# Attention steps of a two-block network: projections two steps ahead of the rotation products, output tiles over more steps

## The edit

- The tile of head 1's keys is projected ahead of step 0, and the halves of the tiles of heads 2 and 3 take steps 0 to 7.
- ScalarE copies a tile two steps ahead of its rotation product, by a function of its own (`copy_at`). `rope_at` is as before.
- Projected tiles of the steps go to bank 7, and rotation products to bank 6 (the last to bank 7).
- The `outs` tiles begin in step 8. Steps 8, 9, 12, 15 and 19 hold a whole tile (four k-slices), steps 10, 11, 13, 14, 16 and 17 half a tile. VectorE's additions move with `OUT_AT`.

```diff
-OUT_AT = (10, 11, 12, 13, 14, 15, 17, 19)
+OUT_AT = (8, 9, 11, 12, 14, 15, 17, 19)
+OUT_STEPS = {8: (0, 0, 4), 9: (1, 0, 4), 10: (2, 0, 2), 11: (2, 2, 4), 12: (3, 0, 4), 13: (4, 0, 2), 14: (4, 2, 4),
+             15: (5, 0, 2), 16: (6, 0, 2), 17: (6, 2, 4), 19: (7, 0, 4)}
 def tile_at(n):
-    return (1 + (n + 2) // 4, (n // 2 + 1) % 2, n % 2) if 0 <= n < 10 else None
+    return (2 + n // 4, n // 2 % 2, n % 2) if 0 <= n < 8 else None
+def copy_at(n):
+    return (1 + (n + 2) // 4, (n // 2 + 1) % 2) if n % 2 == 0 and n <= 8 else None
...
         for g in range(HT):
             b.take(("mix", l, g), 2 + g)
-        qk(1, 0)
+        qk(1, 0, 6)
+        qk(1, 1, 7)
         for n in range(ATT_STEPS):
...
-                b.take(("rope", "qk"[turned[1]], l, turned[0]), 6 + turned[1])
+                b.take(("rope", "qk"[turned[1]], l, turned[0]), 7 if n == 10 else 6)
...
-                qk(*tile[0:2])
+                qk(*tile[0:2], 7)
             if n in OUT_AT:
                 m = OUT_AT.index(n)
-                out("outs", m, 6 + m % 2)
+                out("outs", m, 7 - m if m < 2 else 6 + m % 2)
...
                 sgu_hi(0)
+                ensure(gqk + 3 + LOOK)
                 sgu_hi(1)
-                ensure(gqk + 3 + LOOK)
+                qk_out(1, 0)
+                ensure(gqk + 4 + LOOK)
                 for n in range(ATT_STEPS):
-                    if (turned := rope_at(n)) is not None:
-                        qk_out(*turned)
+                    if (copied := copy_at(n)) is not None:
+                        qk_out(*copied)
...
-                    if n in OUT_AT:
-                        ensure(STR["outs", l].g0 + OUT_AT.index(n) // 2 + 1 + LOOK)
+                    if n in OUT_STEPS:
+                        ensure(STR["outs", l].g0 + OUT_STEPS[n][0] // 2 + 1 + LOOK)
...
                 project(1, 0)
+                project(1, 1)
...
                     if n == 15:
-                        out_tile("outs", OUT_AT.index(n), x_hi, x_lo, range(2, HT))
-                    elif n in OUT_AT[:-2]:
-                        if n == OUT_AT[0]:
-                            pe.wait_ge(lo_ready, SPL["sgu", l] + HT)
-                        out_tile("outs", OUT_AT.index(n), x_hi, x_lo)
-                    if n in (16, 17):
-                        out_tile("outs", DT - 2, x_hi, x_lo, range(2 * (n - 16), 2 * (n - 16) + 2))
+                        out_tile("outs", 5, x_hi, x_lo, range(2, HT))
+                    elif n in OUT_STEPS and n != OUT_AT[-1]:
+                        m, k0, k1 = OUT_STEPS[n]
+                        out_tile("outs", m, x_hi, x_lo, range(k0, k1))
```

More of the change, by code:

```diff
@@ L329, in bank_plan, with qk @@
             b.take(("va", l, t), t, st["va", l].g0 + 3)
-        def qk(t, j):
-            b.take(("qk"[j], l, t), 6 + j, st["qk", l, t // 2].g0 + 2 * (t % 2) + j)
+        def qk(t, j, bank):
+            b.take(("qk"[j], l, t), bank, st["qk", l, t // 2].g0 + 2 * (t % 2) + j)
         def out(name, m, bank):
             b.take((name, l, m), bank, st[name, l].g0 + m // 2 if m % 2 else None)
-        qk(0, 0)
-        qk(0, 1)
+        qk(0, 0, 6)
+        qk(0, 1, 7)
         b.take(("rope", "q", l, 0), 6)
@@ L2733, in _ @@
                         out_tile("outs", DT - 1, x_hi, x_lo)
+                    if n == OUT_AT[0]:
+                        pe.wait_ge(lo_ready, SPL["sgu", l] + HT)
                     if n in (7, 11, 15):
@@ L2738, in _ @@
                     if n == 15:
-                        out_tile("outs", OUT_AT.index(n), x_hi, x_lo, range(0, 2))
+                        out_tile("outs", 5, x_hi, x_lo, range(0, 2))
                     if n in (15, 16, 17):
```

## The program it belongs to

```python
def first_block(x, positions, ...):
    h = x
    for l in range(DEPTH):                                   # DEPTH = 2
        n = rmsnorm(h, attn_norm[l])
        u, v_sgu, q, k, v_att = jnp.split(n @ w_in[l], ...)  # five parts of 512 columns
        u, v_sgu = jax.nn.gelu(u), jax.nn.gelu(v_sgu)
        y_sgu = sgu_mixer(u, v_sgu, ...)                     # the gated half
        y_att = diff_attention(q, k, v_att, positions, ...)  # 4 heads, rotary q and k, causal
        h = h + jnp.concatenate([y_sgu, y_att], -1) @ w_out[l]
        h = h + conv_ffn(rmsnorm(h, ffn_norm[l]), ...)
    return rmsnorm(h, final_norm)

# in diff_attention, for each block of 128 queries and each head:
#   q, k = apply_partial_rope(q), apply_partial_rope(k)
#   p = softmax(mask(q @ k^T * scale))          two score maps per head
#   attn = p[:, :, 0] - lam * p[:, :, 1]
#   o = attn @ v;  then rmsnorm(o, subln_g) * (1 - lambda_init)
```

## Baseline

| what | value |
|---|---|
| median of 3 runs | 1814.86 us (1813.71 to 1814.91) |
| span of the profiled execution | 1809.1 us |
| PE busy | 1770.8 us, 98% |
| DVE busy | 1123.6 us, 62% |
| ACT busy | 780.7 us, 43% |
| POOL busy | 987.3 us, 55% |
| granted TensorE clock in the attention steps of layer 0 | 1.00 |
| steps 2, 3, 4 of layer 0 (112.69 to 118.00, to 122.50, to 128.55): DVE busy | 5.10 of 5.31, 4.29 of 4.50, 5.56 of 6.05 us |
| 12 matmuls of an output tile in step 13 of layer 0, up to the transposition behind them | 171.15 to 174.00 us |
| addition of an output tile to `h` on VectorE | 0.69 us |

### Its profile

The page is one execution under the profiler, slowest core; times in us unless marked ns, Lnnn a source line. Parts: engine busy times, 40 slices in busy tenths (PEclk is TensorE's granted clock), DMA queues, the critical chain, the costliest instruction groups (busy, mean ns, idle before and its releaser), DMA issues. The chain is left out here.

```text
span 1809.1 us, 26088 instructions
## 1 busy us (share of the span) xinstructions
PE 1770.8 (98%) x9009; PEld 1440.2 (80%) x9009; DVE 1123.6 (62%) x1862; ACT 780.7 (43%) x1270; POOL 987.3 (55%) x1228
## 2 busy tenths in 40 slices
PE   8999999999999999999999999999999989999998
PEld 6867888888888886788888888877666778899886
DVE  4777656566656338756666655654486567666665
ACT  5434543333334334443333333456576664333332
POOL 6543445555465543255465564447311558888885
PEclk9999999999999999999999999999999999999999
DMA  7221224443423221122443332413201112223321
GB/s 255 94 94 47 82 75 158 151 147 120 151 93 117 93 93 48 47 105 105 151 162 123 134 125 93 140 50 109 101 2 48 47 47 94 93 95 115 117 94 47
DMA packets 102183, 183.73 MB, mean 102 GB/s; under 512 B 6810, under 2 KB 66892, under 8 KB 100044
## 3 DMA queue, kind: packets, MB, share of 16 engines
q1 hardware_dynamic: 101916, 182.46, 28.7%
q10 hardware_dynamic: 176, 0.07, 0.0%
HBM read 180.42 MB, written 2.10 MB: 101 GB/s over the span
## 5 line engine op out<-in xcount | busy, mean ns | idle before, releaser
L979 POOL TENSOR_TENSOR w_lo<-raw,w_hi 128x256 fp32r<-128x256 f32 (+1 forms) x1124 | 909.8, 843 | 796.6 <-ACT w_hi L1048 793.0
L2460 PE MATMUL ps<-n_hi,w_hi 128*128 128x512 f32 (+1 forms) x1320 | 509.0, 386 | 3.9 <-ACT zc L1351 1.8
L2462 PE MATMUL ps<-n_hi,w_lo 128*128 128x512 f32 (+1 forms) x1320 | 499.7, 379 | 0.0
L2461 PE MATMUL ps<-n_lo,w_hi 128*128 128x512 f32 (+1 forms) x1320 | 499.1, 378 | 0.0
L1048 ACT ACTIVATE w_hi<-raw 128x1024 fp32r<-128x1024 f32 (+2 forms) x331 | 307.7, 937 | 353.1 <-PE ps L2462 235.9
L2460 PEld LDWEIGHTS ps<-n_hi,w_hi 128*128 128x128 f32 x1320 | 248.1, 188 | 54.2 <-issue 7.2
L2461 PEld LDWEIGHTS ps<-n_lo,w_hi 128*128 128x128 f32 x1320 | 248.3, 188 | 47.3 <-issue 2.6
L2462 PEld LDWEIGHTS ps<-n_hi,w_lo 128*128 128x128 f32 x1320 | 247.9, 188 | 47.7
L2004 DVE TENSOR_TENSOR ps<-ps,sq 128x512 f32<-128x512 f32 x88 | 61.3, 699 | 181.3 <-PE ps L2462 178.9
L2460 PE MATMUL ps<-x_hi,w_hi 128*128 128x512 f32 x416 | 167.2, 402 | 0.1
L2462 PE MATMUL ps<-x_hi,w_lo 128*128 128x512 f32 x416 | 162.2, 390 | 0.0
(11 more groups left out here) (357 smaller groups left out, 2639.5 us busy)
## 6 DMA issues: line engine op xcount, KB each, us to landing
raw<-in_w_up SPq DMA_DIRECT2D x44, 1024.0 KB, 6.6
raw<-in_w_ff SPq DMA_DIRECT2D x32, 1024.0 KB, 6.5
raw<-in_w_in SPq DMA_DIRECT2D x26, 1024.0 KB, 6.1
zb<-in_ada_w SPq DMA_DIRECT2D x16, 1536.0 KB, 8.2
raw<-in_w_down SPq DMA_DIRECT2D x44, 512.0 KB, 4.2
raw<-in_w_out SPq DMA_DIRECT2D x12, 1024.0 KB, 6.5
raw<-in_w_in SPq DMA_DIRECT2D x4, 512.0 KB, 8.1
za<-in_x SPq DMA_DIRECT2D x4, 512.0 KB, 6.0
```

Source lines behind the costliest of these rows:

```text
L979: last = pool.tensor_tensor(part[0], part[1], part[2], ALU.subtract)
L2460: pe.matmul(out, l_hi, r_hi, start=start, stop=False)
L2461: pe.matmul(out, l_hi, r_lo, start=False, stop=False)
L2462: return pe.matmul(out, l_lo, r_hi, start=False, stop=stop)
```

## Timing with the edit

The kernel needs nearly the same time, 0.31% more.

The changed kernel takes 1820.28 us in the median of 6 runs (1818.80 to 1822.51), the kernel before 1814.88 us beside it (1813.71 to 1815.80). The ratio is 1.0031, with a 95% interval of 1.0021 to 1.0041: slower by 5.6 us by the ratio (the medians themselves differ by 5.4 us), and by 3.8 to 7.4 us at the ends of the interval.

What follows compares the result with a forecast made beforehand. TensorE almost always busy, VectorE's chains closing steps: of 5.5 us moved, 2.1 return and 3.4 are lost, less 0.4 gained, 3.0 a layer, 6.0 for two, 5.5 taken: 1820.4 us, 8 in 10 between 1814.5 and 1823.5.

Steps and rivals of the forecast that it cites:

- The early waits: First block's attention steps: waits of 0.36, 0.49 and perhaps 0.88 us removed in each layer, only 0.4 us counted as gained.
- the third wait: The 0.88 us ahead of an attention product: time saved at the second wait mostly turns into a longer one here.
- Steps 10, 11 and 13: Half tiles of about 1.4 us: in 10 and 11 about 0.7 of 2.8 us comes back, in 13 the half returns.
- Step 14: Its half tile, about 1.4 us, is lost: step 15's transposition already waits 0.34 us for VectorE's copy.

## Afterwards

### Why the prediction was right

The forecast was 1820.4 us, and 1820.28 us were measured. Its sum for a layer: 5.5 us of products moved ahead of the attention steps, of which 2.1 us come back in the lighter steps 10 to 14, less 0.4 us gained by shorter early waits, so 3.0 us lost; of the 6.0 us for both layers it took 5.5.

**The main cause.** The change moves 24 matmuls, 5.44 us a layer, to a place ahead of the attention steps where VectorE has nothing to do, and the lighter steps 10 and 11 and the early step 4 cannot run as fast as TensorE alone would, because VectorE's chains end them. Of the 5.44 us, 2.1 us a layer were lost, 4.2 us in both. Direct evidence: with six matmuls (1.38 us) added in step 11 of the changed kernel, that step stayed at 6.59 us, and the ratio to the kernel before was 1.0029 against 1.0031. With two of VectorE's operations of step 10 left out, step 11 fell to 5.64 us and the ratio to 1.0018, while the same cut in the kernel before gained nothing (1.0008, 0.9998 to 1.0018). With the output tiles left in their old steps and only the projections moved ahead, the ratio was 1.0039, and at the full clock the attention steps of a layer were 1.6 us longer, so most of the loss does not come from the spreading of the tiles.

**The early waits.** It was said that only 0.4 us a layer of the three early waits would be gained, because VectorE was busy for 5.10 of 5.31 us there and the third wait would grow. Right: 0.36 and 0.49 us vanished, 0.88 us became 1.54, and steps 0 to 4 together are 0.4 us shorter. The third wait is for a copy by ScalarE that stands behind exponentials, and these wait for VectorE's maxima; with 3.5 us of VectorE's work moved ahead of the steps the wait was 0.51 us.

**Steps 10, 11 and 13.** Forecast for steps 10 and 11: 0.7 of 2.8 us come back. The forecast followed VectorE from the masked maxima with which it begins step 10 to its copy of a finished head's sums out of bank 4 of PSUM, which the transposition of step 11 waits for, and only one addition leaves this chain. The mechanism was right, and 0.4 us came back. The chain from the first maximum of step 10 to that copy went from 9.56 us (155.34 to 164.90) to 9.15 us (160.81 to 169.96). An addition of 0.69 us occupies VectorE for 0.60 us when the next operation follows at once, and small operations grew by 0.2 us. The half tile of step 13 came back whole, as forecast: 4.73 us became 3.33.

**Step 14: the term that was mis-sized.** The forecast counted its half tile (six matmuls, 1.4 us) as lost, since the transposition of step 15 waits for VectorE's copy out of bank 4 already. It came back: step 14 is 1.35 us shorter, and the wait is 0.36 us against 0.34. VectorE's chain from the maximum of step 14 to that copy became 1.5 us shorter by itself, from 7.85 us (175.62 to 183.47) to 6.34 us (179.64 to 185.98). With this half tile, 3.1 us came back in steps 10 to 14 where the forecast had 2.1. VectorE's first maximum of step 14 and two of its operations on probabilities there, before:

```profile
175.62 0.56 DVE L1919 CUSTOM_DVE_ANT_0 zy<-ps,const 128x384 f32<-128x384 f32 x1 [0.73 <-PE ps L2718]
...
177.71 0.91 DVE L1938 TENSOR_SCALAR zy<-zy,small 128x256 f32<-128x256 f32 x1
178.65 0.84 DVE L1939 SCALAR_TENSOR_TENSOR zy<-zy,small 128x256 f32<-128x256 f32 x1
```

and changed:

```profile
179.64 0.56 DVE L1929 CUSTOM_DVE_ANT_0 zy<-ps,const 128x384 f32<-128x384 f32 x1
...
181.13 0.34 DVE L1948 TENSOR_SCALAR zy<-zy,small 128x256 f32<-128x256 f32 x1
181.51 0.48 DVE L1949 SCALAR_TENSOR_TENSOR zy<-zy,small 128x256 f32<-128x256 f32 x1
```

GpSimd's work on a low part of the weights ran at these times, before and changed:

```profile
176.33 2.88 POOL L979 TENSOR_TENSOR w_lo<-raw,w_hi 128x256 fp32r<-128x256 f32 x4 [5.77 <-ACT w_hi L1048]
```

```profile
176.56 2.79 POOL L987 TENSOR_TENSOR w_lo<-raw,w_hi 128x256 fp32r<-128x256 f32 x4 [12.19 <-ACT w_hi L1056]
```

Before, it lay over step 14's operations; changed, over step 13's, where VectorE had stood idle for 1.63 us before. The change itself moved it, which the forecast overlooked: ScalarE makes the next high part of the weights in the step in which an output tile of a new block begins, and GpSimd follows it. Output tile 4 now begins in step 13 (ScalarE's high part at 175.37 us) and began in step 14 before (175.14 us). The Trainium skill, "GPSIMD Engine Reference", section "1. Specifications", says that GpSimd shares its SBUF interfaces with VectorE and contends with VectorE's instructions that read two SBUF inputs or run in a two-port mode. The trace agrees: the same operations take 0.91 and 0.84 us beside GpSimd's work and 0.34 and 0.48 us without it. No run here moved GpSimd's work by itself, so this cause rests on the timelines alone.

**Why the total was right all the same.** The steps give 4.2 us where the prediction took 5.5. The rest of the measured 5.6 us lies within its interval, and part of it is likely the granted clock of TensorE, which the prediction did not have. In layer 1 of the changed kernel's profile the wait of 1.68 us is followed by matmuls that start 0.43 us apart instead of 0.23, and the windows view shows a granted clock of 0.71 there (the number ahead of the last two):

```profile
744.44 0.41 PE L2680 MATMUL ps<-const,zy 128*128 128x128 f32 x2 [1.68 <-DVE more L1960]
...
746.80 0.63 PE L2470 MATMUL ps<-x_hi,w_hi 128*128 128x512 f32 x1
747.22 0.63 PE L2471 MATMUL ps<-x_lo,w_hi 128*128 128x512 f32 x1
```

```profile
744.77:750.63 5.86, 5.81 (x25) 4.46 (x24) 2.52 (x11) 1.26 (x5) 0.00 (x0) 0.71 0.00 0
```

That costs 1.6 us (5.86 us for the step instead of 4.28 us in layer 0). It comes in some executions only. The six timed runs of the changed kernel list a mean clock of 0.9968, those of the kernel before 0.9980 (27 runs) and 0.9975 (13 others), and among the 27 a clock lower by 0.001 went with 1.1 us more; an estimate from that is 0.8 to 1.3 us for the clock. It is not shown that the change caused this difference, and the turns of the second block's last loop (last section) can shift a median too, so how the rest divides is open. One term of the forecast was too large, the lost half tile, and one was not counted, the clock. That the total came out within 0.2 us is luck; that it is a loss of some 4 to 6 us, and why, is not.

### What to carry to other kernels

Filler that is taken out of a step saves time only as far as the other engine's chain in that step has room: follow the chain to the operation that ends it, by starts and not by durations, and look at what runs beside it. Work that is moved to a place where the second-busiest engine has nothing to do is paid there in full, here 5.44 us, of which only some comes back. If filler must move, move some of that engine's work along with it: here 3.5 us of VectorE's work moved to the same place took 2.0 us off the attention steps, and the ratio went from 1.0031 to 1.0006, further than the steps explain.

### What the runs showed of the hardware

- A wait of TensorE of 1.7 to 2.2 us can cost some 1.6 us again in clock, but does not do so each time. Behind the wait of 1.68 us in layer 1, and behind one of 2.19 us in layer 0 of the kernel with only the projections moved, matmuls ran for a while at the lower level, 1.2 GHz, and the granted clock was 0.71 and 0.73. Behind the same waits in the other layer it stayed at 1.00, and so it did in both layers behind waits of 1.68 and 1.69 us in the kernel with VectorE's work moved ahead. The Trainium skill, "TensorE: Matmul & The Clock Gate", section "Part 1: The HAM clock gate", says that the clock depends on how busy the engine has been and that the point of change varies from run to run; the two layers of one execution agree with that.
- Beside GpSimd's work some of VectorE's operations are much longer (0.34 to 0.91 us for one over 128x256, 0.28 to 0.83 us over 128x128), while the rotation's first product, which reads PSUM, kept its 0.69 us, so the placement of one engine's work sets the length of another's chain.
- In the second block's last loop TensorE waits 0.58 us for nothing that the profile shows, ahead of the first product of a turn, in one turn before and in five turns of the changed kernel:

```profile
PE ps L2460 <- issue: 0.6, 1, 0.6
```

```profile
PE ps L2470 <- issue: 2.9, 5, 0.6
```

  In the profiles of the five other kernels it was there one to five times, without a link to their edits: once in the one with six matmuls more, five times in the one with VectorE's work moved ahead, and five times in the kernel before with two operations of VectorE left out, whose schedule is the old one. A turn with it takes 43.13 us instead of 42.3, so it moves a single profiled span by several us. What it is stays open.
